# Expert sums of a PEER layer on TensorE: four picks of a step in one burst by row parts, with one wait and one drain

**Profile.** One profiled execution on the slowest core, in us unless ns is written; L12 is line 12 of the kernel. 1 busy time (PEld: TensorE's weight loads), 2 busy tenths in 40 slices (PEclk: granted clock), 3 DMA queues, 4 the chain that ended last, 5 costly groups with the idle time before them and its releaser, 6 DMA issues.

```text
span 2511.3 us, 41570 instructions
## 1 busy us (share of the span) xinstructions
PE 1696.6 (68%) x15972; PEld 996.4 (40%) x15972; DVE 1562.8 (62%) x4298; ACT 652.8 (26%) x1669; POOL 808.2 (32%) x832
## 2 busy tenths in 40 slices
PE   7999987876666444334499999878766774333344
PEld 6556876654333100000065568766443440000000
DVE  3644156566767787878636531655666667778775
ACT  2423033331313222222333221333322222222222
POOL 0121022333443444444202110232334434444441
PEclk9999998988778655655699999999877875655555
DMA  6134849999999999999742358699999999999995
GB/s 217 66 118 179 318 187 417 417 412 419 419 420 417 419 417 418 419 415 416 312 155 76 128 192 285 251 417 417 415 419 419 419 420 420 416 418 415 418 418 244
DMA packets 156805, 852.78 MB, mean 340 GB/s; under 512 B 19312, under 2 KB 39280, under 8 KB 72640
## 3 DMA queue, kind: packets, MB, share of 16 engines
q0 software_dynamic: 95280, 677.24, 65.2%
q1 hardware_dynamic: 61328, 172.89, 18.7%
HBM read 843.35 MB, written 6.71 MB: 338 GB/s over the span
## 4 chain that ended last, share of the span: by engine, by line
DMA 40%; PE 25%; DVE 9%; PEld 7%; issue 7%; POOL 4%; PEldq 4%; ACT 3%; DVEq 1%; SPq 0%; ACTq 0%; POOLq 0%
DMA MIX_RINGS<-in_peer_uv_dram,IDX 21%; DMA W<-in_peer_uv_dram,IDX 14%; PE ps L750 7%; PEld ps L818 5%; PEldq L993 4%; PE ps L1040 3%; PE ps L768 3%; POOL MIX_RINGS L699 2%; DMA WQKV_E<-in_peer_uv_dram,IDX 2%; PE ps L756 2%; DMA SPARE<-in_peer_uv_dram,IDX 2%; POOL W L699 1%; DVE MIX_RINGS L1604 1%; DVE W L1604 1%; PE ps L778 1%
## 5 line engine op out<-in xcount | busy, mean ns | idle before, releaser
L699 POOL DMA_INDIRECT MIX_RINGS<-in_peer_uv_dram,IDX x368 | 413.4, 1123 | 788.8 <-PEq L993 449.5
L991 PE MATMUL ps<-MIX_RINGS,DG 32*32 32x512 f32 x5888 | 433.0, 885 | 341.6 <-ACT DG L1242 320.7
L991 PE MATMUL ps<-W,DG 32*32 32x512 f32 x2688 | 214.7, 924 | 206.4 <-ACT DG L1242 196.5
L1604 DVE CUSTOM_DVE_ANT_0 MIX_RINGS<-MIX_RINGS 128x1024 f32<-128x1024 f32 x208 | 251.8, 1225 | 96.5 <-DMA MIX_RINGS<-in_peer_uv_dram,IDX 88.9
L1604 DVE CUSTOM_DVE_ANT_0 MIX_RINGS<-MIX_RINGS,WQKV_E 128x1024 f32<-128x1024 f32 x160 | 195.4, 1227 | 155.0 <-DMA MIX_RINGS<-in_peer_uv_dram,IDX 149.8
L991 PEld LDWEIGHTS ps<-MIX_RINGS,DG 32*32 32x32 f32 x5888 | 68.1, 123 | 562.3 <-ACT DG L1242 399.4
L699 POOL DMA_INDIRECT W<-in_peer_uv_dram,IDX x168 | 193.4, 1151 | 293.7 <-PEq L993 207.0
L1242 ACT ACTIVATE DG<-eyes,WV 128x32 f32<-128x32 f32 x640 | 153.2, 310 | 513.3 <-DVEq L1617 513.3
L1236 ACT ACTIVATE GV<-AV 128x4 f32<-128x4 f32 x160 | 32.8, 205 | 789.9 <-DVEq L1605 789.8
L818 PE MATMUL ps<-HT,W 128*128 128x192 f32 x768 | 155.6, 367 | 68.6 <-issue 48.5
L818 PEld LDWEIGHTS ps<-HT,W 128*128 128x128 f32 x768 | 148.2, 220 | 76.3 <-issue 76.2
(11 more groups left out here) (281 smaller groups left out, 2953.8 us busy)
## 6 DMA issues: line engine op xcount, KB each, us to landing
W<-in_merge_w_dram SPq DMA_DIRECT2D x40, 1024.0 KB, 5.0
W<-in_merge_w_dram SPq DMA_DIRECT2D x60, 512.0 KB, 12.8
WQKV_E<-in_qkv_w_dram SPq DMA_DIRECT2D x16, 1536.0 KB, 7.4
W<-in_query_w_dram SPq DMA_DIRECT2D x16, 1024.0 KB, 12.1
W<-in_w_in_dram SPq DMA_DIRECT2D x12, 1024.0 KB, 10.3
W<-in_query_w_dram SPq DMA_DIRECT2D x20, 512.0 KB
W<-in_out_w_dram SPq DMA_DIRECT2D x8, 1024.0 KB, 13.5
MIX_RINGS<-in_out_w_dram SPq DMA_DIRECT2D x6, 1024.0 KB, 9.7
```

What stands on the lines that cost most here:

```text
L699: pool.indirect_dma_start(UV[r], None, table, bass.IndirectOffsetOnAxis(IDX[:, n % 2, j:j + 1], 0))\
L991: pe.matmul(ps[o:o + QUAD, n:n + 512], w[a:a + QUAD, :], v[a:a + QUAD, d * 512:(d + 1) * 512], start=p == BEGIN_T[t] * GROUP, stop=False, ...
L1604: dve.tensor_tensor_reduce(u, u, HN[t], 1.0, 0.0, ALU.mult, ALU.add, AV[:, j:j + 1])
```

**Timings so far.**

- time, median of 3 runs: 2523.11 us (2519.11 to 2523.95)
- profiled execution, its own time: 2513.09 us
- its span: 2511.3 us
- TensorE matmul / weight load busy: 1696.6 us (68%) / 996.4 us (40%)
- VectorE busy: 1562.8 us (62%)
- ScalarE / GpSimd busy: 652.8 us (26%) / 808.2 us (32%)
- moved by DMA: 852.78 MB, of it 677.24 MB by the queue of the gathers
- mean granted TensorE clock: 0.788

**Reference program.**

```python
def expert_block(args):
    xb, ib, gb = args
    act = jax.nn.gelu(jnp.einsum('nd,nhkd->nhk', xb, u[ib]), approximate=False)
    return jnp.einsum('nhk,nhkd->nd', gb * act, v[ib])
```

**Patch.** A step waits once, for all four `DG`, and issues the products of the four picks row part by row part: in each row part picks 0 and 1 with their two halves, then picks 2 and 3, which add to the same PSUM places. One drain follows, and it frees four slots at once. `start`, which begins a sum anew, is set for the first two picks of a tile's first step, as before.

```diff
-                for p in range(s * GROUP, (s + 1) * GROUP, 2):
-                    pe.wait_ge(*dg_ready.at(l, p + 2))
-                    pair = [(UV[SLOT_OF[p + i]][:, D_MODEL:ROW_UV], DG[:, (p + i) % N_DG, :]) for i in range(2)]
-                    for r in range(P // QUAD):
-                        a, n = r * QUAD, (acc + r) * 512
-                        for k, (v, w) in enumerate(pair):
-                            for d in range(2):
-                                o = (2 * d + k) * QUAD
-                                pe.matmul(ps[o:o + QUAD, n:n + 512], w[a:a + QUAD, :], v[a:a + QUAD, d * 512:(d + 1) * 512],
-                                          start=p == BEGIN_T[t] * GROUP, stop=False, skip_group_check=True)
-                    pe.drain().then_inc(uv_free.sem, 2)
+                p = s * GROUP
+                pe.wait_ge(*dg_ready.at(l, p + GROUP))
+                four = [(UV[SLOT_OF[p + i]][:, D_MODEL:ROW_UV], DG[:, (p + i) % N_DG, :]) for i in range(GROUP)]
+                for r in range(P // QUAD):
+                    a, n = r * QUAD, (acc + r) * 512
+                    for k, (v, w) in enumerate(four):
+                        for d in range(2):
+                            o = (2 * d + k % 2) * QUAD
+                            pe.matmul(ps[o:o + QUAD, n:n + 512], w[a:a + QUAD, :], v[a:a + QUAD, d * 512:(d + 1) * 512],
+                                      start=s == BEGIN_T[t] and k < 2, stop=False, skip_group_check=True)
+                pe.drain().then_inc(uv_free.sem, GROUP)
```

**Outcome.** The edit cost 0.68% of the run time.

The changed kernel takes 2534.69 us (median of 5 runs, 2533.80 to 2540.91), beside 2519.11 us for the kernel before timed beside it: ratio 1.0068, 95% interval 1.0053 to 1.0083. The ratios of this document are estimates with their own intervals and not quotients of two medians (that would be 1.0062 here). It is slower by 0.7%, outside the range of 2516 to 2534 us that was given. The profiled execution took 2533.95 us with a span of 2532.2 us, 20.9 us more than the span before.

A forecast was written before the change was run, and what follows sets the result against it. The prediction took the bytes of gathered expert rows and weights to bound the kernel, with shorter bursts hidden behind the transfers. Only 0.5 us at each layer's last step counted, about -1 us in sum: 2522 us, range 2516 to 2534 us.

The forecast's parts named there:

- the transfers bound the kernel while the gathers run: In the 1662 us where the changed code runs, bytes of expert rows and weights bind; the change moves no byte.
- The queued gathers gave up slack: Late in a layer and in the chunk stage, eight and five picks queue; slots freed 2.2 us later leave it filled.
- the size and the sign of the change in one burst: Each step loses one wait and one drain, so its products get some 0.2 to 0.5 us shorter.
- the strongest way to the other side: Row parts finish four products before the next starts, so bursts take up to twice as long; slower by over 0.2%: 0.22.
- The term of the ends: Only the last step of each layer, ending in a drain, shows: 0.5 us less twice, about -1 us.
- The rival forecast of 2548 us: In the chunk stage, bursts by row parts lose 1 us in each of 26 steps; slower by over 0.2%: 0.22.
- Late freeing of two slots: The first pair's two slots come free some 2.2 us later in each step; the gather queue stays filled, no cost.

**Why the prediction was wrong.**

**That the transfers bound the kernel while the gathers run** held nearly throughout: with TensorE 435 us busier, the two long stretches of gathers (378 to 1190 us and 1620 to 2470 us) still move 415 and 413 GB/s instead of 417 and 418, and with the order by row parts in 156 of 160 steps, but not in the last two of each layer, the kernel took 2519.51 us, ratio 1.0007 (0.9996 to 1.0018). The queued gathers gave up slack, as was reckoned: the last gather of layer 1 took 22.26 us from issue to landing before and 16.21 us after. The exception is the stretch of the query projections, where 7.4 us bursts (at the low clock) alternate with projections of 7 to 10 us, and slots came free for three steps 15.6 and 13.4 us apart while four picks need 10 us of transfer. DMA fell there to 301 GB/s for 12 us in layer 0, and in layer 1 to 397 GB/s for 70 us, beside 415 and 420 GB/s before.

**The step that failed is the size and the sign of the change in one burst.** The prediction took a step's products to get 0.2 to 0.5 us shorter, because one wait and one drain go away. At the low clock (granted 0.50) a step took 7.36 us instead of 4.26 us. That the burst goes by row parts was named only as the strongest way to the other side, and the sum was made without it.

**The main cause of the slowdown is that order.** By row parts, a 32x32 tile of TensorE gets its next product after only three others, and the later row parts come late: in one burst pick 1 started in row part 2 1.94 us and in part 3 3.71 us after part 0, where it had started in all four within 0.09 us. With the old order put back inside the same single burst, with its one wait, one drain and four slots freed at once, the burst took 4.08 us and the kernel 2515.73 us, ratio 0.9991 (0.9979 to 1.0004) to the kernel before. With two row parts taken together the burst took 5.66 us and the kernel 2521.26 us, ratio 1.0011 (1.0000 to 1.0022). The page "TensorEngine Tiling (Array Packing)" of the Trainium skill says in "Key Properties" that different tiles can execute loads and products in parallel; the trace agrees where the issue order lets it, with 16 records started within 0.11 us before the change.

**Why the later row parts are late** is read from starts alone. In the last burst of layer 0, pick 0 comes from `W`, pick 1 from `SPARE` and picks 2 and 3 from `MIX_RINGS`:

```profile
1259.12 1.06 PE L991 MATMUL ps<-W,DG 32*32 32x512 f32 x2 [3.60 <-ACT DG L1242]
1259.13 1.06 PE L991 MATMUL ps<-SPARE,DG 32*32 32x512 f32 x2
1259.18 1.06 PE L991 MATMUL ps<-W,DG 32*32 32x512 f32 x2
1259.20 1.06 PE L991 MATMUL ps<-SPARE,DG 32*32 32x512 f32 x2
...
1260.20 1.01 PE L991 MATMUL ps<-W,DG 32*32 32x512 f32 x1
1260.83 1.14 PE L991 MATMUL ps<-MIX_RINGS,DG 32*32 32x512 f32 x8
1261.06 1.06 PE L991 MATMUL ps<-W,DG 32*32 32x512 f32 x2
1261.08 1.07 PE L991 MATMUL ps<-SPARE,DG 32*32 32x512 f32 x2
```

Picks 0 and 1 of part 1 start 0.06 us after those of part 0. Picks 2 and 3 of part 0 stand ahead of them in the program, and the first of these starts only 1.71 us after the burst's start. So TensorE looks past waiting products. Part 2 comes later: one record of pick 0 starts there after 1.08 us, and pick 1 only 1.95 us after its start in part 0. The page "TensorE: Matmul & The Clock Gate" of the Trainium skill, section "The mechanism", gives TensorE a window of 64 instructions in which weight loads are pulled ahead of running products. A row part of this burst is 16 product records and 16 loads, so by an estimate from that page the window spans two row parts, which agrees with parts 0 and 1 starting together; no run here measures the window itself. The same section has products start strictly in program order; the starts in this trace differ from that, and the measurement decides.

**The term of the ends was mis-sized.** The prediction gave 0.5 us less for each layer's last step. At the end of layer 0 two bursts stand in a row on the path, with the normalised tokens' transposes between them, and at the end of layer 1 one: in the trace these stretches took 8.8 us and 3.4 us more. With the order by row parts in the last two steps of each layer alone, 4 bursts of 160, the kernel took 2527.32 us, ratio 1.0032 (1.0022 to 1.0042). By the ratios that is 10.3 us above the single burst with the order by pairs throughout (11.6 us by the medians), the larger part of the loss. Rounded, the 8.8 us are 3.1 us for the first burst (4.26 to 7.36 us), 3.8 us for the second (from its first product to the next product behind it, 4.66 us before and 8.50 us after), 0.8 us because each burst waits for all four weights (1.0 us from the first weight to the burst, 0.6 us before), 0.8 us in the stretch with the transposes, and 0.2 us behind. The clock has a part in this. The granted clock was 0.95 in the transposes before (1244 to 1248 us) and 0.62 after (1252 to 1256 us). The last burst began at the high clock before (first fence) and at the low clock after (second fence), as the products' 0.62 and 1.06 us show. Ahead of it TensorE had run a burst of 4.26 us (1240.02 to 1244.28) and the transposes before, and a burst of 7.36 us and the transposes after, with an idle time of 3.21 and 3.60 us behind them.

```profile
1250.32 0.62 PE L991 MATMUL ps<-W,DG 32*32 32x512 f32 x2 [3.21 <-ACT DG L1242]
...
1254.98 1.96 PE L1008 MATMUL ps<-YT_SALL,eyes 64*32 64x512 f32 x16 [1.27 <-ACT YT_SALL L1363]
```

```profile
1259.12 1.06 PE L991 MATMUL ps<-W,DG 32*32 32x512 f32 x2 [3.60 <-ACT DG L1242]
...
1267.62 1.96 PE L1008 MATMUL ps<-YT_SALL,eyes 64*32 64x512 f32 x16 [1.14 <-ACT YT_SALL L1363]
```

In the second burst the clock counts for little. With the order by pairs in the last two steps of each layer alone, this burst began at the low clock as well, and the same stretch took 4.96 us (1251.58 to 1256.54). So of its 3.8 us some 0.3 us go with the clock, and the rest with the order:

```profile
1251.58 1.06 PE L991 MATMUL ps<-W,DG 32*32 32x512 f32 x2 [3.63 <-ACT DG L1242]
...
1256.54 1.09 PE L1008 MATMUL ps<-YT_SALL,eyes 64*32 64x512 f32 x16 [1.25 <-ACT YT_SALL L1363]
```

**The rival forecast of 2548 us** was near the mechanism (row parts held up behind each other, up to twice the time; parts 0 and 1 do start together, and the burst took 1.7 times as long) and had the wrong place. It put the loss into the stage of the chunk products, the first 13 steps of a layer, and next to nothing was lost there: from the first dot product to the last of these steps the change took 0.5 us less than the kernel before in layer 0 and 0.7 us more in layer 1, and the transfers stayed at 417 GB/s from 378 to 530 us.

**Late freeing of two slots**, by some 2.2 us, was held to cost nothing. So it measured: the single burst with the order by pairs frees four slots at once and is not slower than the kernel before (2515.73 us, ratio 0.9991).

**What to carry to other kernels.**

Where small products are packed into the 16 tiles of TensorE, issue one product for every tile before any tile gets its second: at the low clock the same 64 records took 3.65 to 4.08 us in that order, 5.66 us with two row parts at a time and 7.36 us row part by row part. When an engine beside the bottleneck gets slower, don't stop at its slack in the saturated stretch; look at the ends of the stages, where nothing overlaps: here 4 bursts of 160 made the larger part of the loss.

**What the runs showed of the hardware.**

TensorE started products of row part 1 ahead of waiting products of row part 0 that come earlier in the program (0.06 us after the burst's start, beside 1.71 us), but pick 1 of part 2 only 1.95 us after that of part 0, behind both records of a product on part 0's tiles (0.86 us apart at the low clock). At the high clock (granted 1.00 from 792 to 797 us) the burst by row parts was stretched too, 3.93 us from 792.76 to 796.69 us, beside 2.52 us for the two pairs from 813.15 to 815.67 us before; so the loss is a matter of order at either clock.

More of these products didn't raise the clock. Late in layer 1 (2110 to 2470 us), where nearly all of TensorE's work is these bursts, it was busy 40% of the time before at a granted clock of 0.57, and 73% after at 0.50.
